# A hybrid mixer on eight cores: another order of the first loads and of the first work of each engine

### What is the reference?

```python
def hybrid_mixer(h, w_in, w_out, ...):
    proj = jnp.einsum('bld,dn->bln', h, w_in)
    (a_b, a_c, a_x, a_z, b_z, b_x, b_bm, b_cm, b_dt, c_a, c_g, c_z) = jnp.split(proj, IN_SPLITS, axis=-1)
    y_a = a_b * causal_dwconv(a_c * a_x, conv_a_w) * jax.nn.silu(a_z)
    xbc = jax.nn.silu(causal_dwconv(jnp.concatenate([b_x, b_bm, b_cm], axis=-1), ssm_conv_w, ssm_conv_b))
    xs, bs, cs = jnp.split(xbc, ..., axis=-1)
    y_b = rmsnorm(ssd_scan(xs, bs, cs, b_dt, dt_bias, a_log, d_skip) * jax.nn.silu(b_z), ssm_norm_g)
    u = layernorm(causal_dwconv(c_a * jax.nn.sigmoid(c_g), conf_conv_w, conf_conv_b), conf_ln_g, conf_ln_b)
    y_c = jax.nn.silu(u) * jax.nn.silu(c_z)
    return jnp.einsum('blm,md->bld', jnp.concatenate([y_a, y_b, y_c], axis=-1), w_out)

h = h + rmsnorm(hybrid_mixer(rmsnorm(h, pre_g), ...), post_g)
```

### What does the change do?

The loads start with the whole of tile 0, then the parameters, the first of four pieces of x's first chunk (two k each, 228 KB), the whole of tile 1, the other three pieces, and `w_dt`; before it was the parameters, `w_dt`, and halves of tile 0, of x (456 KB) and of tile 1. The products of the first chunk go piece by piece for B0 and B1 together, within a piece sorted by kind (hi by hi, lo by hi, hi by lo), with 18 products of the identity before them and 6 more behind B0's first. `dt_chunk(0)` comes after all of these, and `stats(0)` behind B0's second chunk. ScalarE rounds half of the second chunk before it squares the first; VectorE makes `dt_join` first, prepares `wdt` later, and makes half of the second chunk's rests before the sums of squares of the first.

```diff
-WARM_UP = 10
+WARM_UP, WARM_BETWEEN = 18, 6
...
+    def x_in_for(c, k):
+
+        return x_half_in[c, k // (KD // 2)] if c else x_piece_in[k // 2]
...
-        def load_half(t, h):
-            cols = slice(HALF * h, HALF * (h + 1))
-            eng.dma_start(w_raw[:, t, cols], w_tiles[t, :, cols]).then_inc(w_in[t] if h else first_in[t], 16)
-
-
+        def load_piece(p):
+            ks = slice(2 * p, 2 * p + 2)
+            eng.dma_start(x_in[0][:, ks, :], x_chunks[0][:, ks, :]).then_inc(x_piece_in[p], 16)
+
+        load_w(0)
         eng.dma_start(prm[:], params).then_inc(prm_in, 16)
+        load_piece(0)
+        load_w(1)
+        for p in range(1, KD // 2):
+            load_piece(p)
         eng.dma_start(wdt_raw[:], w_dt).then_inc(wdt_in, 16)
-        load_half(0, 0)
-        load_x(0, 0)
-        load_half(0, 1)
-        load_x(0, 1)
-        load_half(1, 0)
-        load_half(1, 1)
...
         head_half(0, 0)
+        head_half(0, 1)
         eng.wait_ge(prm_in, 16)
-        head_in(0, range(4))
-        head_half(0, 1)
-        head_in(0, range(4, KD))
+        head_in(0, (0, 1))
         head_half(1, 0)
         head_half(1, 1)
+        head_in(0, range(2, KD))
         split[0] = 2
+        head_in(1, range(4))
         squares(0)
-        head_in(1)
+        head_in(1, range(4, KD))
         rms(0)
         squares(1)
...
+        def first_products(p, tiles):
+
+            h = p // 2
+            a, w, _ = CH[0]
+            for k in (2 * p, 2 * p + 1):
+                cols = slice(k * P, (k + 1) * P)
+                eng.wait_ge(hhi_done, k + 1)
+                for b in tiles:
+                    eng.wait_ge(whi_done if h else first_hi, b + 1)
+                    mm(ps[:, b, 0:w], w_hi[:, b, cols], h_hi[:, k, a:a + w], start=(k == 0), stop=False)
+            for k in (2 * p, 2 * p + 1):
+                cols = slice(k * P, (k + 1) * P)
+                for b in tiles:
+                    eng.wait_ge(wlo_dve if h else first_lo, b + 1)
+                    mm(ps[:, b, 0:w], w_lo[:, b, cols], h_hi[:, k, a:a + w], start=False, stop=False)
+            for k in (2 * p, 2 * p + 1):
+                cols = slice(k * P, (k + 1) * P)
+                eng.wait_ge(h_ready, k + 1)
+                for b in tiles:
+                    last = mm(ps[:, b, 0:w], w_hi[:, b, cols], h_lo[:, k, a:a + w], start=False, stop=(k == KD - 1))
+                    if k == KD - 1:
+                        last.then_inc(l_done, 1)
...
-        for _ in range(WARM_UP):
-            mm(ps[:, bT, 0:P], ident[:], ident[:], start=True, stop=True)
-        for half in (range(KD // 2), range(KD // 2, KD)):
-            dt_chunk(0, half)
-            long_chunk(B0, 0, half)
-        long_chunk(B1, 0)
+        def warm(n):
+            for _ in range(n):
+                mm(ps[:, bT, 0:P], ident[:], ident[:], start=True, stop=True)
+
+        warm(WARM_UP)
+        first_products(0, (0,))
+        warm(WARM_BETWEEN)
+        first_products(0, (1,))
+        for p in range(1, KD // 2):
+            first_products(p, (0, 1))
+        dt_chunk(0)
         dt_chunk(1)
+        long_chunk(B0, 1)
         stats(0)
-        long_chunk(B0, 1)
+        long_chunk(B1, 1)
         spread(0)
-        long_chunk(B1, 1)
         dt_chunk(2)
...
-        eng.wait_ge(prm_in, 16)
         B0, B1 = ("B", 0), ("B", 1)
...
-
-        eng.wait_ge(wdt_in, 16)
-        after()
-        eng.tensor_tensor(wdt[:, :, 0:HEADS], wdt_raw[:], prm_col("pre_g", 0, KD).unsqueeze(2).broadcast_to([P, KD, HEADS]),
-                          ALU.mult).then_inc(wdt_ready, 1)
-        for h in range(2):
-            rest_half(0, h)
-            rest_in(0, range(4 * h, 4 * h + 4))
-        for h in range(2):
-            rest_half(1, h)
-        split[0] = 2
-        evac_dt(0)
 
         eng.wait_ge(consts, 3)
         step(eng.tensor_tensor(dt_join[:], ident[:, 0:HEADS], ident[:, DTW:DTW + HEADS], ALU.add))
         for j in (2, 3):
             after()
             step(eng.tensor_tensor(dt_join[:], dt_join[:], ident[:, DTW * j:DTW * j + HEADS], ALU.add))
+        rest_half(0, 0)
+        rest_half(0, 1)
+        eng.wait_ge(prm_in, 16)
+        rest_in(0, (0, 1))
+        rest_half(1, 0)
+        rest_half(1, 1)
+        rest_in(0, range(2, KD))
+        eng.wait_ge(wdt_in, 16)
         after()
+        eng.tensor_tensor(wdt[:, :, 0:HEADS], wdt_raw[:], prm_col("pre_g", 0, KD).unsqueeze(2).broadcast_to([P, KD, HEADS]),
+                          ALU.mult).then_inc(wdt_ready, 1)
+        split[0] = 2
+        evac_dt(0)
+        rest_in(1, range(4))
+
         sum_squares(0)
-        rest_in(1)
+        rest_in(1, range(4, KD))
         evac_dt(1)
         inverse(0)
         sum_squares(1)
```

More of the change, by code:

```diff
@@ L195, in hybrid_mixer_kernel @@
     prm_in, wdt_in, x_own_in, pg_in = map(sem, ("prm_in", "wdt_in", "x_own_in", "pg_in"))
-    x_half_in = [sem(f"x_half_in{i}") for i in range(6)]
+    x_piece_in = [sem(f"x_piece_in{p}") for p in range(KD // 2)]
+    x_half_in = {(c, h): sem(f"x_half_in{c}{h}") for c in (1, 2) for h in range(2)}
     w_in = [sem(f"w_in{s}") for s in range(SLOTS)]
     more_in = [sem(f"more_in{j}") for j in range(len(MORE))]
-    first_in = [sem(f"first_in{t}") for t in range(2)]
     first_hi, first_lo = map(sem, ("first_hi", "first_lo"))
@@ L304, in load_x @@
             ks = slice(KD // 2 * h, KD // 2 * (h + 1))
-            eng.dma_start(x_in[c][:, ks, :], x_chunks[c][:, ks, :]).then_inc(x_half_in[2 * c + h], 16)
-        def load_half(t, h):
-            cols = slice(HALF * h, HALF * (h + 1))
-            eng.dma_start(w_raw[:, t, cols], w_tiles[t, :, cols]).then_inc(w_in[t] if h else first_in[t], 16)
+            eng.dma_start(x_in[c][:, ks, :], x_chunks[c][:, ks, :]).then_inc(x_half_in[c, h], 16)
+        def load_piece(p):
+            ks = slice(2 * p, 2 * p + 2)
+            eng.dma_start(x_in[0][:, ks, :], x_chunks[0][:, ks, :]).then_inc(x_piece_in[p], 16)
+        load_w(0)
         eng.dma_start(prm[:], params).then_inc(prm_in, 16)
+        load_piece(0)
+        load_w(1)
+        for p in range(1, KD // 2):
+            load_piece(p)
         eng.dma_start(wdt_raw[:], w_dt).then_inc(wdt_in, 16)
-        load_half(0, 0)
-        load_x(0, 0)
-        load_half(0, 1)
-        load_x(0, 1)
-        load_half(1, 0)
-        load_half(1, 1)
         for c in (1, 2):
@@ L348, in square_sum @@
                 for h in range(2):
-                    eng.wait_ge(x_half_in[2 * c + h], 16)
+                    eng.wait_ge(x_half_in[c, h], 16)
                 a = PREFIX - (KC - 1) - CH[2][0]
@@ L431, in head_in @@
             for k in ks:
-                if k % (KD // 2) == 0:
-                    eng.wait_ge(x_half_in[2 * c + k // (KD // 2)], 16)
+                if k % (KD // 2 if c else 2) == 0:
+                    eng.wait_ge(x_in_for(c, k), 16)
                 act(h_hi[:, k, a:a + w], x_in[c][:, k, :], ACT.Copy, scale=prm_col("pre_g", k)).then_inc(hhi_done, 1)
@@ L464, in head_half @@
             cols = slice(HALF * h, HALF * (h + 1))
-            eng.wait_ge(w_in[t] if h else first_in[t], 16)
+            eng.wait_ge(*loaded(t))
             act(w_hi[:, t, cols], w_raw[:, t, cols], ACT.Copy).then_inc(whi_done if h else first_hi, 1)
         head_half(0, 0)
+        head_half(0, 1)
         eng.wait_ge(prm_in, 16)
-        head_in(0, range(4))
-        head_half(0, 1)
-        head_in(0, range(4, KD))
+        head_in(0, (0, 1))
         head_half(1, 0)
         head_half(1, 1)
+        head_in(0, range(2, KD))
         split[0] = 2
+        head_in(1, range(4))
         squares(0)
-        head_in(1)
+        head_in(1, range(4, KD))
         rms(0)
@@ L671, in _, with products @@
         mm = eng.matmul
[L673 to L679, removed]
+        def products(s, dst, a, w, first_chunk=None):
+            for k in range(KD):
                 if first_chunk is not None:
@@ L687, in products, with long_chunk @@
             return last
-        def long_chunk(tile, q, ks=range(KD)):
+        def first_products(p, tiles):
[19 more added lines that the diff above has]
+                        last.then_inc(l_done, 1)
+        def long_chunk(tile, q):
             t, n = TI[tile], LQ[tile, q]
-            if q == 0 and t > 1:
+            if q == 0:
                 eng.wait_ge(*lo_ready(t))
@@ L698, in long_chunk @@
             bank = n if tile[0] == "B" else n % 3
-            last = products(slot(t), ps[:, bank, 0:w], a, w, t if q == 0 and t < 2 else None, q if t == 0 else None, ks)
-            if ks[-1] == KD - 1:
-                last.then_inc(l_done, 1)
+            products(slot(t), ps[:, bank, 0:w], a, w, q if t == 0 else None).then_inc(l_done, 1)
         def halo_tile(tile):
@@ L756, in spread, with dt_chunk @@
             last.then_inc(spread_done, 1)
-        def dt_chunk(c, ks=range(KD)):
+        def dt_chunk(c):
             a, w, _ = CH[c]
@@ L764, in dt_chunk @@
                 eng.wait_ge(dtc_evac, c)
-            for k in ks:
```

(8 more changed lines are left out.)

### What does the profiler show before the change?

The page is one execution under the profiler, slowest core; times in us unless marked ns, Lnnn a source line. Parts: engine busy times, 40 slices in busy tenths (PEclk is TensorE's granted clock), DMA queues, the critical chain, the costliest instruction groups (busy, mean ns, idle before and its releaser), DMA issues.

```text
span 265.7 us, 4378 instructions; the slowest of 8 cores (264.5 to 265.7 us)
## 1 busy us (share of the span) xinstructions
PE 253.8 (96%) x1685; PEld 234.6 (88%) x1685; DVE 220.8 (83%) x449; ACT 134.7 (51%) x200; POOL 22.3 (8%) x30
## 2 busy tenths in 40 slices
PE   6599899999999999999999999999999999999991
PEld 6479688999999999999999988998997998887881
DVE  1597976998899977898598899979987849989983
ACT  2696462772697540301213345144386267678943
POOL 3034340000000000000000000000000000012603
PEclk9799999999999999999999999999999999999997
DMA  5999623305520571254067048038115507999932
GB/s 79 327 332 329 240 84 100 137 2 158 168 71 1 158 185 54 52 190 158 0 176 221 1 114 247 36 88 263 47 33 164 200 5 173 297 306 323 297 108 79
DMA packets 11508, 39.87 MB, mean 150 GB/s; under 512 B 1248, under 2 KB 1504, under 8 KB 11488
## 3 DMA queue, kind: packets, MB, share of 16 engines
q1 hardware_dynamic: 11488, 39.60, 48.7%
HBM read 39.07 MB, written 0.52 MB: 149 GB/s over the span
## 4 chain that ended last, share of the span: by engine, by line
PE 75%; DVE 16%; DMA 3%; ACT 3%; issue 1%; SPq 1%; DVEq 0%
PE ps L714 13%; PE ps L686 12%; PE ps L685 11%; PE ps L684 11%; PE ps L880 5%; DVE w_lo L1043 4%; PE ps L728 4%; PE ps L729 3%; PE ps L730 3%; DVE h_lo L1051 3%; DMA x_in<-x_chunk 3%; PE ps L866 3%; DVE x_in L1061 2%; ACT x_in L442 2%; DVE x_in L1058 2%
## 5 line engine op out<-in xcount | busy, mean ns | idle before, releaser
L684 PE MATMUL ps<-h_hi,w_hi 128*128 128x346 f32 (+4 forms) x240 | 80.3, 334 | 0.1
L686 PE MATMUL ps<-h_hi,w_lo 128*128 128x346 f32 (+4 forms) x240 | 77.7, 324 | 0.0
L685 PE MATMUL ps<-h_lo,w_hi 128*128 128x346 f32 (+4 forms) x240 | 77.6, 324 | 0.0
L1043 DVE TENSOR_TENSOR w_lo<-w_raw,w_hi 128x1024 fp32r<-128x1024 f32 x42 | 50.8, 1231 | 4.3 <-ACT w_hi L425 4.3
L684 PEld LDWEIGHTS ps<-h_hi,w_hi 128*128 128x128 f32 x240 | 45.7, 191 | 1.9 <-issue 1.2
L685 PEld LDWEIGHTS ps<-h_lo,w_hi 128*128 128x128 f32 x240 | 45.8, 191 | 0.3
L686 PEld LDWEIGHTS ps<-h_hi,w_lo 128*128 128x128 f32 x240 | 45.7, 190 | 0.4
L425 ACT ACTIVATE w_hi<-w_raw 128x1024 fp32r<-128x1024 f32 x42 | 41.9, 1046 | 0.2 <-DMA w_raw<-w_tiles 0.2
L499 ACT ACTIVATE xs<-xr,prm 128x694 f32<-128x694 f32 (+1 forms) x16 | 13.1, 820 | 54.4 <-DVE xr L1083 54.4
L714 PE MATMUL ps<-h_own,w_raw 128*128 128x130 f32 (+2 forms) x288 | 37.3, 285 | 0.0
L714 PEld LDWEIGHTS ps<-h_own,w_raw 128*128 128x128 f32 x288 | 35.8, 190 | 0.0
(11 more groups left out here) (180 smaller groups left out, 350.2 us busy)
## 6 DMA issues: line engine op xcount, KB each, us to landing
w_raw<-w_tiles SPq DMA_DIRECT2D x60, 512.0 KB, 5.0
x_in<-x_chunk SPq DMA_DIRECT2D x2, 940.0 KB, 14.2
x_in<-x_chunk SPq DMA_DIRECT2D x2, 684.0 KB, 9.9
w_raw<-w_tiles SPq DMA_DIRECT2D x4, 256.0 KB, 8.1
more_raw<-w_tiles SPq DMA_DIRECT2D x2, 512.0 KB, 7.9
x_in<-x_chunk SPq DMA_DIRECT2D x2, 456.0 KB, 8.0
pg<-post_g SPq DMA_DIRECT2D x1, 512.0 KB, 8.6
x_tm<-x_own SPq DMA_DIRECT2D x1, 512.0 KB, 9.5
```

The lines of the kernel that those rows point to most:

```text
L684: mm(dst, hi, h_hi[:, k, a:a + w], start=(k == 0), stop=False)
L685: mm(dst, hi, h_lo[:, k, a:a + w], start=False, stop=False)
L686: last = mm(dst, lo, h_hi[:, k, a:a + w], start=False, stop=(k == KD - 1))
L1043: eng.tensor_tensor(halves("lo", s), halves("raw", s), halves("hi", s).bitcast(F32), ALU.subtract).then_inc(wlo_dve, 1)
```

### How fast was the old version?

| | |
|---|---|
| time, median of 3 (lowest to highest) | 267.61 us (267.36 to 268.09) |
| profiled execution | 267.46 us |
| its span on the slowest core, core 1 | 265.7 us (cores 264.5 to 265.7) |
| busy: TensorE, VectorE, ScalarE, GpSimd | 253.8, 220.8, 134.7, 22.3 us |
| TensorE busy in 5 to 8 us, 8 to 11 us | 1.36, 1.28 us |
| TensorE busy in 25 to 30 us, 30 to 35 us | 4.66, 4.64 of 5 us |
| granted TensorE clock in 8 to 11 us, 11 to 15 us, 15 to 20 us | 0.78, 0.74, 1.00 |
| DMA share in 0 to 5 us, 5 to 8 us, 8 to 30 us | 0.40, 0.92, 0.97 to 1.04 |
| chain that ended last, whole span | TensorE 75%, VectorE 16%, DMA 3%, ScalarE 3% |

### What did the forecast say?

The prediction took VectorE and ScalarE to set the pace up to about 42 us. The last second-chunk residual moving from 23.16 to 24.3 us gave +1.1, less 0.5 for earlier loads: +0.6, 268.2 us, range 266.5 to 269.5.

### Did it help?

Change in run time: +0.83%.

The changed kernel takes 270.09 us (269.96 to 270.37) against 267.59 us for the kernel before: +2.5 us, a ratio of 1.0083 with a 95% interval of 1.006 to 1.0107. The profiled execution took 270.37 us, its cores 266.5 to 268.7 us.

A forecast was written before the change was run, and what follows sets the result against it.

The forecast's parts named there:

- the path: First dt chunk behind 36 products (12.5 to 16.6 us), then VectorE's copy 0.4, residuals 2.0, sums 2.15, residuals 2.0: 24.3 us.
- marker: End of the last residual (h_lo) of x's second chunk on VectorE, 23.16 us before the change, forecast 24.3: +1.1 us.
- a credit of 0.5 us for earlier loads: At the start, large loads come first where the DMA share was 0.40: some 0.5 us off the +1.1, an estimate.
- the arrivals were earlier: Loads at 0.31 us per 100 KB: tile 1 lands near 11.1 us, the last piece of x near 13.2 us.
- The strongest way to the other side: A whole tile ahead of small loads fills DMA engines 2 us earlier, moving all chained to arrivals: 266.7 us.
- GpSimd's squares "add little": GpSimd's squares now fall on VectorE's residuals; on two w_lo they already cost 0.67 us, so they add little.
- a shift of that marker moves the end one for one: After its early waits TensorE is nearly gapless, so a shift of its start should move the end equally.
- the late statistics cost nothing by themselves: Statistics behind B0's second chunk delay ScalarE's squares about 1 us, which should vanish in VectorE's wait for GpSimd.

### Why was the prediction wrong: the slower clock and GpSimd's squares were left out?

The forecast was 268.2 us (range 266.5 to 269.5), +0.6 us; measured were 270.09 us, +2.5.

**The main cause.** The change sets the first dt chunk (8 small products on the raw x) behind all the first products of B0 and B1. VectorE, GpSimd's squares and ScalarE's squares all wait for it: VectorE's copy stood idle 2.76 us. That makes the residuals of the second chunk late (the last one at 24.61 us instead of 23.16 on the slowest core, 24.16 instead of 22.58 in the mean of the cores), TensorE waits up to 1.90 us for one in mid-chunk, and on six of eight cores its granted clock falls behind the wait. With the loads and sorted products kept, the statistics back in their old place and the dt chunk moved two pieces forward, the kernel took 0.9986 of the time before; with the dt chunk left at the end, 1.0108. That difference, 3.3 us, hangs on the place of this one chunk (its weights are also prepared two residuals earlier). In the kernel before, the same chunk moved to the end alone cost 5.2 us; a part of that is a longer first wait of TensorE and a lower clock behind it, which the changed kernel doesn't have (on core 7, 3.85 us instead of 3.08, and 0.50 instead of 0.77 in 11 to 15 us).

**Right: the path.** The forecast took the last residual of the second chunk as its marker. It followed the dt chunk behind 36 products, then the copy, four residuals, the sums, four residuals, and put the marker at 24.3 us, less a credit of 0.5 us for earlier loads. Measured were 24.61 us.

**Right: the arrivals were earlier, and it didn't help beyond TensorE's products.** That credit was about what came: the dt chunk was forecast to end at 17.7 us and ended at 17.15. Tile 0 was in use at 4.68 us, 3.5 us earlier than its first half before (2.7 us in the mean of the cores), and tile 1 at 10.10 us where 11.1 was estimated. What that gave was lost in the order of the work on TensorE: VectorE had the first chunk's residuals done at 14.25 us and, but for 0.28 us on the dt weights, stood still until 17.21. The strongest way to the other side, 2 us from earlier loads, failed for this reason.

**Wrong: GpSimd's squares "add little".** The first four residuals took 3.00 us beside GpSimd's product of 0.95 us and sum of 0.82, the next four 2.03 without them: +0.97 us on the path. The forecast saw that these squares already cost 0.67 us in the kernel before, on two `w_lo`, and took the difference to be small. But the measured 23.16 us holds that cost, and the 24.3 us, added up from residuals of 2.0 us per four, holds none. This is the term that brings the forecast's marker from 23.8 (with the credit) to near the measured 24.61. The Trainium skill, SBUF — State Buffer, section Who interferes with whom, says that a VectorE instruction with two inputs in SBUF contends with a GpSimd instruction that reads SBUF. The trace agrees: the two residuals beside GpSimd's two instructions took 1.13 and 0.98 us, the two behind them 0.56 each, and each of the first two ended 0.37 us after the GpSimd instruction beside it.

**Wrong, and the step that failed: a shift of that marker moves the end one for one.** The marker moved by 1.45 us (1.6 in the mean of the cores) and the time by 2.5. The forecast treated TensorE as following VectorE and gave it no loss of its own. But the residuals now came in two groups of four with 2.13 us of sums between, and TensorE, which had begun the chunk 0.81 us earlier than before, ran dry in the gap. Behind the 1.90 us wait the granted clock was 0.57 to 0.65 in 23 to 27 us on six cores, near the lower of its two levels (1.2 of 2.4 GHz) for much of it: products of 342 columns came every 0.28 us, not 0.16. Two cores kept 1.00, one after the same wait and one after 1.61 us; they reached the second statistics 8.89 us after its end, the other six 9.73 to 9.77, although the two then waited 0.57 us for VectorE's sums. With the wait filled by products of the identity all cores kept the clock, and the kernel took 1.006 of the time before, not 1.0083; that is 0.6 us, with intervals that overlap. The other 1.6 us stayed, and there every core waited 0.57 or 0.58 us for VectorE's sums at the second statistics, which began at 31.54 us in the mean (29.90 before, 32.30 in the changed kernel): that is the late VectorE chain. In that run the marker was 1.5 us later than before in the mean and the second statistics 1.6, so one for one held nearly for VectorE's chain and failed by what the clock added, 0.8 us. Put together, an estimate from these rows: 0.6 forecast, 1.0 for GpSimd, 0.8 for the clock, 2.4 of the measured 2.5 us.

**Right: the late statistics cost nothing by themselves.** The kernel before with only the statistics, the rounding and the residuals in the new order took 1.0006 (0.9995 to 1.0017) of its time.

A mend on VectorE's side alone, the copy behind four residuals, gave back about 1.0 us (1.0047): on four cores the second dt chunk then waited 1.91 to 2.93 us for the copy. The Trainium skill, PSUM — Partial Sum Buffer, section Engine vs sequencer instructions, says that the queues of ScalarE, VectorE and GpSimd are strictly first in, first out, and that products start in program order. The trace of the changed kernel agrees: at 15.04 us ScalarE began to round the second chunk, and VectorE, with its queue's head waiting for the dt chunk, took none of it up until 17.52.

What stays open: the exact split of the 2.5 us between the wait, the clock and the late sums, as the chains overlap and differ from core to core, and the figures by core are of one execution each; and whether the whole change with only the dt chunk moved forward would be faster still, which was not run.

### What carries over to other kernels?

When the first products are regrouped so that TensorE never waits for data, look for the small product whose result other engines need, and keep it early: here 1 us of TensorE work at the end of 4 us of products held up three engines. Compute the finish of each in-order queue's head, not only of the data, and compare the two chains at each place where TensorE takes operands one by one. A wait of 2 us in mid-kernel has to be priced with the slower products behind it.

### What did the runs show of the hardware?

In one execution of the changed kernel TensorE waited 1.61 to 1.90 us, with a wait of about 0.56 us some 3.6 us ahead and work between; from 23 to 27 us the granted clock was 0.57 to 0.65 on six of eight cores and 1.00 on two. With the wait filled it was 1.00 on all eight. With the front part alone (the changed loads and first products, the statistics in their old place) a wait of 2.10 us was followed by 0.50 in the same stretch on core 0, and one of the same length by 1.00 on core 5. With the copy behind four residuals, waits of 1.91 us were followed in 19 to 23 us by 0.63 on core 3 and 1.00 on core 7. Waits of 0.5 to 0.7 us at the second statistics left it at 1.00.

A whole tile of 512 KB as the first load was in use at 4.68 us; when the parameters, the dt weights and half a tile came in this order, the half tile was in use at 8.21 us (slowest cores; 4.26 to 5.29 against 6.85 to 8.21 us over all eight). In the first fortieth of the span, 6.7 us, the loads moved 165 GB/s against 79.
